# Output projection of a hybrid decoder layer: the residual's second norm is multiplied out on ScalarE, one block later in its queue, in place of VectorE

## The chip, the cores and the metric

The kernel runs on all 8 cores of one Trainium2 chip, the same program on each with its own 2048 token rows. The metric is the device time of the slowest core in microseconds (us). A change of less than 2% of it counts as no change.

## The reference, cut to what matters

Two sequences of 8192 tokens of width 1024 go through one decoder layer. A token mixer (retention heads and latent attention) ends in a projection with `w_o`; then come a sandwich norm, a gated feed-forward layer and a gated embedding:

```
def rmsnorm(x, w):
    y = x * lax.rsqrt(jnp.mean(x * x, axis=-1, keepdims=True) + EPS)
    return y * w

mix = token_mixer(xn, ...)                  # ends in concat(ret_out, mla_out) @ w_o
h = h + rmsnorm(mix, post_mix_norm)         # the residual
hn = rmsnorm(h, pre_ffn_norm)               # what the feed-forward layer reads
ff = (silu(hn @ w_gate) * (hn @ w_up)) @ w_down
h = h + rmsnorm(ff, post_ffn_norm)
...
```

The change lies between `mix` and `hn`.

## The kernel before, in words

Each core owns 16 blocks of 128 rows. The program is written by hand, one instruction stream for each engine, with semaphores between them; nothing reorders it. The stages are: 1, projections of all tokens; 2, attention; and then a block of code that holds two things in a row, the *mix* (output projection, both norms, functions ending in `_mix`) and *stage 4* (feed-forward layer, output). TensorE (PE) goes on from the one to the other with no barrier.

In the mix, every engine runs over the 16 blocks i. What belongs to one block is spread over several turns of the loops:

- PE, `pe_mix`: 16 matmuls of block i with `w_o` (L1141) into one of two pairs of PSUM banks, signal `p_mx`. Then `turn(i-3)`, 8 transposes (L1132) of the normed rows HN of block i-3. `turn(j)` waits until HN of block j is written (`v_hn` before the change) and until the PSUM bank it writes has been read by `turned(j-2)` (`v_hT`). The matmuls of block i+1 stand behind `turn(i-3)`.
- ScalarE (ACT), `act_mix`: sum of squares of the projected block i (L1161) and its root (L1163, signal `a_rm`); then `stat_h(i-2)`, the same for the residual of block i-2 (L1154, L1156, signal `a_rh`), which waits for the residual (`g_h`).
- VectorE (DVE), `dve_mix`: reciprocal of the root (L1191), then the projected block times that factor and the norm's weights into TM (L1195, signal `v_mx`); `norm_h(i-2)`, that is the reciprocal for the residual (L1176) and the residual HX times it, written as bf16 into HN (L1180, signal `v_hn`); and `turned(i-4)` (L1186), which copies the transposed rows out of PSUM, times `pfn`, into HT (signal `v_hT`). It waits for the transposes (`p_hT`) and for the store of the block two earlier out of the same HT (`d_hn`).
- GpSimd (POOL), `pool_mix`: the input rows HX plus TM (L1212), which makes the residual in HX, signal `g_h`. After block 15 it issues the loads of `w_down` (L1492, 11 of them).
- SyncE (SP), `sp_mix`: issues the store of the residual into `hs` (L1110), the load of the input rows of block i+3 (L1100, five buffers HX), and the store of HT of block i-3 into `hnd` (L1104).

After the mix, PE runs stage 4's gate and up matmuls (L1320, L1322), 16 for each of 22 column groups fc. From the third group on it waits for DVE's product of the group two earlier (L1443), and on DVE these stand behind the last `turned(15)`.

Of the kernel before, what the change touches and what calls it, by code (L numbers as in the profile page):

```python
# [10 lines left out]
AF = mybir.ActivationFunctionType  # L11
ALU = mybir.AluOpType
# [6 lines left out]
NOWN = 16  # L19
# [46 lines left out]
def build_program():  # L66
# [31 lines left out]
    out = nc.dram_tensor("out", [NOWN * 128, D], F32, kind="ExternalOutput").ap()  # L98
# [6 lines left out]
    def sem(name):  # L105
        return es.enter_context(nc.semaphore(name))
# [950 lines left out]
    def at_bf(off, cols):  # L1057
# [7 lines left out]
    NHX = 5  # L1065
# [6 lines left out]
    d_x3 = [sem("d_x3_%d" % i) for i in range(NHX)]  # L1072
    d_hs = [sem("d_hs%d" % i) for i in range(NHX)]
    d_hn = [sem("d_hn%d" % i) for i in range(2)]
    p_mx, a_rm, v_mx, g_h, a_rh, v_hn, p_hT, v_hT = (sem("p_mx"), sem("a_rm"), sem("v_mx"), sem("g_h"), sem("a_rh"),
                                                     sem("v_hn"), sem("p_hT"), sem("v_hT"))

    def own(ib):
        return slice(ib * 128, (ib + 1) * 128)
# [4 lines left out]
    def st_h(i):  # L1084
        return stat[:, 16 + (i % 4) * 4:20 + (i % 4) * 4]
# [7 lines left out]
    def sp_mix(e):  # L1093
        e.dma_start(out=bc_post, in_=post_mix_norm.partition_broadcast(128)).then_inc(d_m3, 16)

        def rows(i):
            if i >= NHX:
                e.wait_ge(d_hs[i % NHX], 16 * (i // NHX))
                e.wait_ge(v_hn, i - NHX + 1)
            e.dma_start(out=HX[i % NHX], in_=x_all[i * 512:i * 512 + 128, :]).then_inc(d_x3[i % NHX], 16)  # L1100

        def turned(i):
            e.wait_ge(v_hT, i + 1)
            e.dma_start(out=hnd[own(i), :], in_=HT[i % 2]).then_inc(d_hn[i % 2], 16)  # L1104

        for i in range(3):
            rows(i)
        for i in range(NOWN):
            e.wait_ge(g_h, i + 1)
            e.dma_start(out=hs[own(i), :], in_=HX[i % NHX]).then_inc(d_hs[i % NHX], 16)  # L1110
            if i + 3 < NOWN:
                rows(i + 3)
            if i >= 3:
                turned(i - 3)
            if i == 8:
                e.wait_ge(d_hn[0], 32)
                e.wait_ge(d_hn[1], 32)
                e.dma_start(out=hnq, in_=hnd[0:512, :].rearrange("(b p) n -> p b n", p=128)).then_inc(d_hq, 16)
        for i in range(NOWN - 3, NOWN):
            turned(i)  # L1120

    def pe_mix(e):
        e.wait_ge(d_wo, 32)
        e.wait_ge(g_wo, 1)

        def turn(i):
            e.wait_ge(v_hn, i + 1)
            if i >= 2:
                e.wait_ge(v_hT, i - 1)
            tb = banks[4 + i % 2].bitcast(BF16)  # L1130
            for kc in range(8):
                ins = e.transpose(out=tb[:, kc * 128:(kc + 1) * 128], in_=HN[i % 2][:, kc * 128:(kc + 1) * 128], identity=ident)  # L1132
            ins.then_inc(p_hT, 1)

        for i in range(NOWN):
            if i >= 2:
                e.wait_ge(v_mx, i - 1)
            for half in range(2):
                c = slice(half * 512, (half + 1) * 512)
                for kc in range(8):  # L1140
                    ins = e.matmul(banks[2 * (i % 2) + half], lhsT=(rt3 if kc < 4 else mla3)[:, kc % 4, own(i)], rhs=w_o3[:, kc, c], start=(kc == 0), stop=(kc == 7))  # L1141
            ins.then_inc(p_mx, 1)
            if i >= 3:
                turn(i - 3)
        for i in range(NOWN - 3, NOWN):
            turn(i)

    def act_mix(e):
        ca.e = e

        def stat_h(j):
            e.wait_ge(g_h, j + 1)
            ca.settle()
            ca.mark(e.activation(out=junk, in_=HX[j % NHX], func=AF.Square, accum_out=st_h(j)[:, 0:1]))  # L1154
            ca.settle()
            e.activation(out=st_h(j)[:, 2:3], in_=st_h(j)[:, 0:1], func=AF.Sqrt, bias=epsc, scale=1.0 / 1024).then_inc(a_rh, 1)  # L1156

        for i in range(NOWN):
            e.wait_ge(p_mx, i + 1)
            ca.settle()  # L1160
            ca.mark(e.activation(out=junk, in_=pairs[i % 2], func=AF.Square, accum_out=st_m(i)[:, 0:1]))  # L1161
            ca.settle()
            e.activation(out=st_m(i)[:, 2:3], in_=st_m(i)[:, 0:1], func=AF.Sqrt, bias=epsc, scale=1.0 / 1024).then_inc(a_rm, 1)  # L1163
            if i >= 2:
                stat_h(i - 2)
        stat_h(NOWN - 2)
        stat_h(NOWN - 1)

    def dve_mix(e):
        cv.e = e  # L1170
        e.wait_ge(d_m3, 16)
        e.wait_ge(d_pf, 32)

        def norm_h(j):
            e.wait_ge(a_rh, j + 1)
            cv.mark(e.reciprocal(out=st_h(j)[:, 3:4], in_=st_h(j)[:, 2:3]))  # L1176
            if j >= 2:
                e.wait_ge(p_hT, j - 1)
            cv.settle()
            e.tensor_scalar(out=HN[j % 2], in0=HX[j % NHX], scalar1=st_h(j)[:, 3:4], scalar2=None, op0=ALU.mult).then_inc(v_hn, 1)  # L1180

        def turned(j):
            e.wait_ge(p_hT, j + 1)
            if j >= 2:
                e.wait_ge(d_hn[j % 2], 16 * (j // 2))
            e.tensor_tensor(out=HT[j % 2].rearrange("p (k t) -> p k t", k=8), in0=banks[4 + j % 2].bitcast(BF16).rearrange("p (k t) -> p k t", k=8),  # L1186
                            in1=pfn.unsqueeze(2).to_broadcast([128, 8, 128]), op=ALU.mult).then_inc(v_hT, 1)

        for i in range(NOWN):
            e.wait_ge(a_rm, i + 1)  # L1190
            cv.mark(e.reciprocal(out=st_m(i)[:, 3:4], in_=st_m(i)[:, 2:3]))  # L1191
            if i >= 2:
                e.wait_ge(g_h, i - 1)
            cv.settle()
            e.scalar_tensor_tensor(out=TM[i % 2], in0=pairs[i % 2], scalar=st_m(i)[:, 3:4], in1=bc_post, op0=ALU.mult, op1=ALU.mult).then_inc(v_mx, 1)  # L1195
            if i >= 2:
                norm_h(i - 2)
            if i >= 4:
                turned(i - 4)
        norm_h(NOWN - 2)  # L1200
        turned(NOWN - 4)
        norm_h(NOWN - 1)
        for i in range(NOWN - 3, NOWN):
            turned(i)

# [49 lines left out]
    def sp_stage4(e):  # L1255
        sp_mix(e)
        e.wait_ge(v_mx, NOWN)
        e.dma_start(out=bc_pf, in_=post_ffn_norm.partition_broadcast(128)).then_inc(d_m4, 16)
        e.dma_start(out=bc_ple, in_=ple_norm.partition_broadcast(128)).then_inc(d_m4, 16)

        def rows(n):
            if n >= 14:
                e.wait_ge(g_h2, n - 1)
            elif n >= 2:
                e.wait_ge(d_h2[n % 2], 16 * (n // 2))
            e.dma_start(out=HR[n % 2], in_=hs[own(n), :]).then_inc(d_hr[n % 2], 16)

        def last_rows(n, sem_):
            e.dma_start(out=H2B[n], in_=hs[own(n), :]).then_inc(sem_, 16)
            e.dma_start(out=EN[n], in_=end[own(n), :]).then_inc(sem_, 16)  # L1270

        hs_stored(e, NOWN)
        e.wait_ge(v_hn, NOWN)
        rows(0)
        rows(1)
        e.wait_ge(d_hn[0], 16 * 8)
        e.wait_ge(d_hn[1], 16 * 8)
        for q in range(4):
            e.wait_ge(p_gu, NFC * (q + 1))
            if q < 3:  # L1280
                e.dma_start(out=hnq, in_=hnd[512 * (q + 1):512 * (q + 2), :].rearrange("(b p) n -> p b n", p=128)).then_inc(d_hq, 16)
            else:
                e.wait_ge(d_es, 16 * 12)
                e.wait_ge(d_h2[0], 16 * 6)
                e.wait_ge(d_h2[1], 16 * 6)
                for n in range(NEAR):
                    last_rows(n, d_near[n // 3])
            for n in range(4 * q, 4 * q + 4):
                if n < 12:
                    e.wait_ge(g_h2, n + 1)  # L1290
                    e.dma_start(out=hs[own(n), :], in_=HR[n % 2]).then_inc(d_h2[n % 2], 16)
                    e.wait_ge(v_en, n + 1)
                    e.dma_start(out=end[own(n), :], in_=enb).then_inc(d_es, 16)
                if n + 2 < NOWN:
                    rows(n + 2)
        e.wait_ge(p_dn, NOWN)

        for n in range(NEAR, 12):
            last_rows(n, d_far[n - NEAR])
        for i in range(NOWN):  # L1300
            e.wait_ge(g_out, i + 1)
            e.dma_start(out=out[own(i), :], in_=H2B[i]).then_inc(d_out, 16)
        e.wait_ge(d_out, 16 * NOWN)
# [79 lines left out]
    def act_stage4(e):  # L1383
        act_mix(e)
        hs_stored(e, NOWN)
        e.wait_ge(v_hn, NOWN)
        for q in range(4):
            for fc in range(NFC):
                n = q * NFC + fc
# [212 lines left out]
```

## Time and profile before

| what | us |
|---|---|
| median of 3 runs | 1906.82 |
| lowest and highest of the 3 | 1905.29, 2036.31 |
| the profiled execution, own time | 1914.7 |
| its span on core 3, the slowest | 1913.1 |
| spans of the other cores in it | 1895.4 to 1912.9 |
| PE busy in that span | 1711.7 (89%) |
| VectorE, ScalarE, GpSimd busy | 881.5, 986.3, 465.0 |

The profile is one execution, and its span runs from the first to the last instruction of the slowest core; the 1.6 us between it and the execution's own time lie around it. Times within the span are us from its start. The mix takes about 1210 to 1330 of it. Busy times are means over stages with different limits, so a stage is read by its own rows.

### The profile page before, as it was taken

To read this page: it belongs to the slowest core of one execution; us is meant where nothing else is said; L and a number is where in the kernel's file an instruction comes from. 1 tells how busy PE (TensorE), PEld (TensorE's weight loads), DVE (VectorE), ACT (ScalarE), POOL (GpSimd) and SP (SyncE) were. 2 spreads that over 40 slices of the span, in tenths; PEclk is the share of its full clock that TensorE was granted. 3 is DMA by queue.
4 is the path that set the end of the run, shared out by engine and by line. 5 is a ranking of instruction groups with operands and counts; after the bars stand their busy time and mean duration, and the time that the engine had idled before them with its cause. 6 is when DMAs were issued, how large, how long until landed. Compare 5 with 4: busy or idle time off the path is not lost. (4 is left out here: it accounts for less than half of the span.)

```text
span 1913.1 us, 34840 instructions; the slowest of 8 cores (1895.4 to 1913.1 us)
## 1 busy us (share of the span) xinstructions
PE 1711.7 (89%) x11872; PEld 1063.5 (56%) x11872; DVE 881.5 (46%) x1716; ACT 986.3 (52%) x1474; POOL 465.0 (24%) x521
## 2 busy tenths in 40 slices
PE   0599999999949999999999999876999999999998
PEld 0255555555527888888888878432444444444433
DVE  0277677677657474275256332385122222121233
ACT  1445545545416888978978889533112122221243
POOL 2366656656440000000000310234001010010134
PEclk9999999999969999999999999876899999999999
DMA  8544444444160000000000736567713031130662
GB/s 210 179 112 111 112 110 112 111 110 111 24 84 2 2 2 2 2 2 2 1 2 2 121 50 104 147 209 169 145 28 133 1 109 51 28 132 1 176 220 111
DMA packets 55161, 159.56 MB, mean 83 GB/s; under 512 B 15408, under 2 KB 17456, under 8 KB 51760
## 3 DMA queue, kind: packets, MB, share of 16 engines
q1 hardware_dynamic: 35440, 116.11, 18.8%
q0 software_dynamic: 19552, 41.23, 13.7%
q8 instruction: 102, 1.67, 0.4%
q14 instruction: 67, 0.55, 0.1%
HBM read 162.37 MB, written 33.55 MB: 102 GB/s over the span
## 5 line engine op out<-in xcount | busy, mean ns | idle before, releaser
L984 ACT ACTIVATE arena<-ps 128x1024 bf16<-128x1024 f32 x576 | 534.5, 975 | 99.5 <-PE ps L945 72.4
L256 PE MATMUL ps<-arena 128*128 128x512 bf16 (+2 forms) x1920 | 378.2, 353 | 86.0 <-DVE arena L570 65.2
L945 PE MATMUL ps<-arena 128*128 128x256 bf16 (+1 forms) x2304 | 354.0, 266 | 13.3 <-ACT arena L984 10.9
L959 PE MATMUL ps<-arena 128*96 128x256 bf16 (+1 forms) x2304 | 335.9, 267 | 0.4 <-DVE arena L1035 0.4
L256 PEld LDWEIGHTS ps<-arena 128*128 128x128 bf16 x1920 | 183.6, 98 | 265.1 <-issue 103.4
L945 PEld LDWEIGHTS ps<-arena 128*128 128x128 bf16 x2304 | 207.8, 97 | 84.8 <-issue 44.2
L959 PEld LDWEIGHTS ps<-arena 128*96 128x96 bf16 x2304 | 248.5, 123 | 7.7 <-issue 1.4
L1031 DVE RECIPROCAL arena<-ps 32x256 f32<-32x256 f32 x64 | 112.2, 1753 | 172.3 <-PE ps L959 171.7
L1393 ACT ACTIVATE arena<-ps 128x512 f32<-128x512 f32 x88 | 52.6, 598 | 247.4 <-PE ps L1322 247.4
L1320 PE MATMUL ps<-arena 128*128 128x512 bf16 x704 | 173.1, 388 | 1.9 <-DVE arena L1463 1.7
L1443 DVE TENSOR_TENSOR arena<-arena,ps 128x512 bf16<-128x512 f32 x88 | 60.6, 689 | 243.4 <-ACT arena L1393 243.4
L1322 PE MATMUL ps<-arena 128*128 128x512 bf16 x704 | 171.5, 386 | 0.0
L1342 PE MATMUL ps<-arena 128*128 128x512 bf16 x704 | 154.5, 378 | 5.4 <-DVE arena L1443 5.4
L885 POOL DMA_DIRECT2D arena<-w_o x2 | 1.6, 784 | 504.2 <-PE ps L959 504.2
L1320 PEld LDWEIGHTS ps<-arena 128*128 128x128 bf16 x704 | 68.9, 98 | 91.9 <-issue 18.7
L1322 PEld LDWEIGHTS ps<-arena 128*128 128x128 bf16 x704 | 68.9, 98 | 88.6 <-issue 13.9
L1342 PEld LDWEIGHTS ps<-arena 128*128 128x128 bf16 x704 | 68.0, 97 | 88.6 <-issue 5.9
L719 POOL TENSOR_TENSOR arena<-arena 128x512 bf16<-128x512 f32 x64 | 81.9, 1280 | 121.7 <-DVE arena L534 121.6
L1398 ACT ACTIVATE arena<-ps 128x1024 bf16<-128x1024 f32 x16 | 16.4, 1024 | 127.9 <-PE ps L1342 127.9
L947 PE MATMUL ps<-arena 128*128 128x128 bf16 x512 | 81.8, 220 | 0.0
L1141 PE MATMUL ps<-arena 128*128 128x512 bf16 x256 | 75.6, 464 | 4.7 <-PEq L1045 3.4
L419 ACT ACTIVATE arena<-arena 128x1024 f32<-128x1024 f32 x64 | 67.0, 1047 | 15.5 <-DMA arena<-x_all 15.0
(202 smaller groups left out, 2125.2 us busy)
## 6 DMA issues: line engine op xcount, KB each, us to landing
arena<-x_all SPq DMA_DIRECT2D x80, 512.0 KB, 3.9
arena<-x_turned POOLq DMA_DIRECT2D x16, 1024.0 KB, 8.8
hs<-arena SPq DMA_DIRECT2D x28, 512.0 KB, 3.2
arena<-hs SPq DMA_DIRECT2D x28, 512.0 KB, 5.5
arena<-w_in SPq DMA_DIRECT2D x8, 1360.0 KB, 14.2
out<-arena SPq DMA_DIRECT2D x16, 512.0 KB, 2.6
end<-arena SPq DMA_DIRECT2D x12, 512.0 KB, 4.0
arena<-end SPq DMA_DIRECT2D x12, 512.0 KB, 13.8
```

Source lines behind the costliest of these rows:

```text
L256: ins = e.matmul(bank[:, 0:ncols], lhsT=xt[:, kc, t], rhs=w_in3[:, kc, c0:c0 + ncols], start=(kc == 0), stop=(kc == 7))
L419: e.activation(out=XS[n % 2], in_=XS[n % 2], func=AF.Square, accum_out=xss[:, n:n + 1]).then_inc(a_sx, 1)
L719: e.tensor_tensor(out=KB[s], in0=KT1[n % 2], in1=KT2[n % 2], op=ALU.add).then_inc(g_kb, 1)
L945: ins = e.matmul(ps[:, c0:c0 + n], lhsT=KTS[h % 3][:, blk * 128:(blk + 1) * 128], rhs=QT3[:, h % 2, q], start=True, stop=(kc < 2 * g))
L947: ins = e.matmul(ps[:, c0:c0 + 128], lhsT=ident, rhs=am3[:, blk - 8 * g, :], start=False, stop=True)
L959: ins = e.matmul(acc[0:96, 256 - n:256], lhsT=VS[h % 3][:, 4 * kc + j, :], rhs=PTS[t % 3][:, j * n:(j + 1) * n], start=(kc == 0 and j == 0 ...
L984: e.activation(out=PTS[t % 3][:, 0:n], in_=pairs[t % 2][:, 0:n], func=AF.Exp).then_inc(a_exp, 1)
L1031: cv.mark(e.reciprocal(out=rd[0:32, :], in_=acc[64:96, 0:256]))
L1141: ins = e.matmul(banks[2 * (i % 2) + half], lhsT=(rt3 if kc < 4 else mla3)[:, kc % 4, own(i)], rhs=w_o3[:, kc, c], start=(kc == 0), stop=( ...
L1320: e.matmul(banks[2 * (fc % 2)], lhsT=wg3[:, kc, f], rhs=hnq[:, :, kc, :], start=(kc == 0), stop=(kc == 7))
L1322: ins = e.matmul(banks[2 * (fc % 2) + 1], lhsT=wu3[:, kc, f], rhs=hnq[:, :, kc, :], start=(kc == 0), stop=(kc == 7))
L1342: ins = e.matmul(banks[4 + 2 * (b % 2) + half], lhsT=actT[:, fc, own(b)], rhs=wd3[:, fc, c], start=(fc == 0), stop=(fc == NFC - 1))
```

## The change

`norm_h` is cut in two. VectorE keeps the reciprocal (now `root_h`, signal `v_rh`). The multiplication of the residual goes to ScalarE as an activation of kind Copy with the reciprocal as its factor for each partition (signal `a_hn`, which takes the place of `v_hn` wherever that was waited for). On ScalarE `norm_h(i-3)` stands at the head of turn i, in front of the sum of squares of block i; the last three follow behind the loop.

```
@@ sp_mix, rows @@
-                e.wait_ge(v_hn, i - NHX + 1)
+                e.wait_ge(a_hn, i - NHX + 1)
@@ pe_mix, turn @@
-            e.wait_ge(v_hn, i + 1)
+            e.wait_ge(a_hn, i + 1)
@@ act_mix @@
+        def norm_h(j):
+            e.wait_ge(v_rh, j + 1)
+            if j >= 2:
+                e.wait_ge(p_hT, j - 1)
+            e.activation(out=HN[j % 2], in_=HX[j % NHX], func=AF.Copy, scale=st_h(j)[:, 3:4]).then_inc(a_hn, 1)
+
         for i in range(NOWN):
+            if i >= 3:
+                norm_h(i - 3)
             e.wait_ge(p_mx, i + 1)
...
             if i >= 2:
                 stat_h(i - 2)
+        norm_h(NOWN - 3)
         stat_h(NOWN - 2)
+        norm_h(NOWN - 2)
         stat_h(NOWN - 1)
+        norm_h(NOWN - 1)
@@ dve_mix @@
-        def norm_h(j):
+        def root_h(j):
             e.wait_ge(a_rh, j + 1)
-            cv.mark(e.reciprocal(out=st_h(j)[:, 3:4], in_=st_h(j)[:, 2:3]))
-            if j >= 2:
-                e.wait_ge(p_hT, j - 1)
-            cv.settle()
-            e.tensor_scalar(out=HN[j % 2], in0=HX[j % NHX], scalar1=st_h(j)[:, 3:4], scalar2=None, op0=ALU.mult).then_inc(v_hn, 1)
+            e.reciprocal(out=st_h(j)[:, 3:4], in_=st_h(j)[:, 2:3]).then_inc(v_rh, 1)
...
             if i >= 2:
-                norm_h(i - 2)
+                root_h(i - 2)
             if i >= 4:
                 turned(i - 4)
-        norm_h(NOWN - 2)
+        root_h(NOWN - 2)
         turned(NOWN - 4)
-        norm_h(NOWN - 1)
+        root_h(NOWN - 1)
```

VectorE's queue from the last product of the loop (block 15) to the end of the mix, before: each reciprocal of the residual's norm (L1176) is followed by the multiplication (L1180).

```order
L1195 SCALAR_TENSOR_TENSOR arena<-ps,arena 128x1024 [waits g_h,v_self]
L1176 RECIPROCAL arena<-arena 128x1 [waits a_rh]
L1180 TENSOR_SCALAR arena<-arena 128x1024 [waits p_hT,v_self]
L1186 TENSOR_TENSOR arena<-ps,arena 128x1024 [waits p_hT,d_hn1]
L1176 RECIPROCAL arena<-arena 128x1 [waits a_rh]
L1180 TENSOR_SCALAR arena<-arena 128x1024 [waits p_hT,v_self]
L1186 TENSOR_TENSOR arena<-ps,arena 128x1024 [waits p_hT,d_hn0]
L1176 RECIPROCAL arena<-arena 128x1 [waits a_rh]
L1180 TENSOR_SCALAR arena<-arena 128x1024 [waits p_hT,v_self]
L1186 TENSOR_TENSOR arena<-ps,arena 128x1024 [waits p_hT,d_hn1]
L1186 TENSOR_TENSOR arena<-ps,arena 128x1024 [waits p_hT,d_hn0]
L1186 TENSOR_TENSOR arena<-ps,arena 128x1024 [waits p_hT,d_hn1]
```

The same stretch of VectorE's queue after the change, where the lines are those of the changed kernel (L1202 is L1195, L1187 the reciprocal, L1193 `turned`).

```order
L1202 SCALAR_TENSOR_TENSOR arena<-ps,arena 128x1024 [waits g_h,v_self]
L1187 RECIPROCAL arena<-arena 128x1 [waits a_rh]
L1193 TENSOR_TENSOR arena<-ps,arena 128x1024 [waits p_hT,d_hn1]
L1187 RECIPROCAL arena<-arena 128x1 [waits a_rh]
L1193 TENSOR_TENSOR arena<-ps,arena 128x1024 [waits p_hT,d_hn0]
L1187 RECIPROCAL arena<-arena 128x1 [waits a_rh]
L1193 TENSOR_TENSOR arena<-ps,arena 128x1024 [waits p_hT,d_hn1]
L1193 TENSOR_TENSOR arena<-ps,arena 128x1024 [waits p_hT,d_hn0]
L1193 TENSOR_TENSOR arena<-ps,arena 128x1024 [waits p_hT,d_hn1]
```

Only the TENSOR_SCALAR rows are gone; the order of the rest is kept.

ScalarE's queue from the last turn of the loop (block 15) to the end of the mix, before:

```order
L1161 ACTIVATE arena<-ps 128x1024 [waits p_mx,a_self]
L1163 ACTIVATE arena<-arena 128x1 [waits a_self]
L1154 ACTIVATE arena<-arena 128x1024 [waits g_h,a_self]
L1156 ACTIVATE arena<-arena 128x1 [waits a_self]
L1154 ACTIVATE arena<-arena 128x1024 [waits g_h,a_self]
L1156 ACTIVATE arena<-arena 128x1 [waits a_self]
L1154 ACTIVATE arena<-arena 128x1024 [waits g_h,a_self]
L1156 ACTIVATE arena<-arena 128x1 [waits a_self]
```

And after, where L1162 is the new multiplication, and L1169 and L1171 are the old L1161 and L1163.

```order
L1162 ACTIVATE arena<-arena 128x1024 [waits v_rh,p_hT]
L1169 ACTIVATE arena<-ps 128x1024 [waits p_mx,a_self]
L1171 ACTIVATE arena<-arena 128x1 [waits a_self]
L1154 ACTIVATE arena<-arena 128x1024 [waits g_h,a_self]
L1156 ACTIVATE arena<-arena 128x1 [waits a_self]
L1162 ACTIVATE arena<-arena 128x1024 [waits v_rh,p_hT]
L1154 ACTIVATE arena<-arena 128x1024 [waits g_h,a_self]
L1156 ACTIVATE arena<-arena 128x1 [waits a_self]
L1162 ACTIVATE arena<-arena 128x1024 [waits v_rh,p_hT]
L1154 ACTIVATE arena<-arena 128x1024 [waits g_h,a_self]
L1156 ACTIVATE arena<-arena 128x1 [waits a_self]
L1162 ACTIVATE arena<-arena 128x1024 [waits v_rh,p_hT]
```

The multiplication of a block stands in front of the sum of squares of the block three later, with a wait for VectorE's reciprocal (`v_rh`).

## Rows read from the trace of the kernel before

**Rows 1.** Waits in the mix, core 3: total us, times, longest

```profile
PE ps L1132 <- DVE arena L1186: 30.8, 9, 7.0
...
PE ps L1132 <- DVE arena L1180: 2.3, 1, 2.3
```

**Rows 2.** PE in order of time, core 3, one period: start, us

```profile
1272.44 1.01 PE L1132 MATMUL ps<-arena 128*128 128x128 bf16 x8 [2.90 <-DVE arena L1186]
1273.25 5.26 PE L1141 MATMUL ps<-arena 128*128 128x512 bf16 x16
...
1286.13 1.01 PE L1132 MATMUL ps<-arena 128*128 128x128 bf16 x8 [2.90 <-DVE arena L1186]
```

**Rows 3.** VectorE in order of time, core 3, block 10

```profile
1280.27 0.16 DVE L1191 RECIPROCAL arena<-arena 128x1 f32<-128x1 f32 x1 [2.34 <-ACT arena L1163]
1280.53 1.28 DVE L1195 SCALAR_TENSOR_TENSOR arena<-ps,arena 128x1024 f32<-128x1024 f32 x1
...
1281.99 2.86 DVE L1180 TENSOR_SCALAR arena<-arena 128x1024 bf16<-128x1024 f32 x1
1284.78 1.21 DVE L1186 TENSOR_TENSOR arena<-ps,arena 128x1024 bf16<-128x1024 bf16 x1
```

**Rows 4.** ScalarE in order of time, core 3, block 10: first and last

```profile
1278.66 1.02 ACT L1161 ACTIVATE arena<-ps 128x1024 bf16<-128x1024 f32 x1 [6.04 <-PE ps L1141]
...
1281.30 0.29 ACT L1156 ACTIVATE arena<-arena 128x1 f32<-128x1 f32 x1
```

**Rows 5.** GpSimd in order of time, core 3: blocks 10 and 15, w_down

```profile
1281.96 2.35 POOL L1212 TENSOR_TENSOR arena<-arena 128x1024 f32<-128x1024 f32 x1 [5.72 <-DVE arena L1195]
...
1315.29 2.34 POOL L1212 TENSOR_TENSOR arena<-arena 128x1024 f32<-128x1024 f32 x1 [3.29 <-DVE arena L1195]
...
1319.69 7.79 POOL L1492 DMA_DIRECT2D arena<-w_down x11
```

**Rows 6.** VectorE in order of time, core 3, end of the mix

```profile
1319.49 0.75 DVE L1180 TENSOR_SCALAR arena<-arena 128x1024 bf16<-128x1024 f32 x1
...
1338.38 1.23 DVE L1186 TENSOR_TENSOR arena<-ps,arena 128x1024 bf16<-128x1024 bf16 x1 [3.29 <-DMA hnd<-arena]
```

**Rows 7.** All of ScalarE by form, core 3: count, busy us, mean ns

```profile
L454 ACT ACT_TABLE_LOAD x16 | 20.5, 1283 | 1.2
...
L1154 ACT ACTIVATE arena<-arena 128x1024 bf16<-128x1024 f32 x16 | 16.7, 1044 | 2.8 <-POOL arena L1212 2.7
...
L439 ACT ACTIVATE arena<-arena 128x2720 bf16<-128x2720 f32 x4 | 10.1, 2554 | 17.8 <-DMA arena<-w_in 17.8
```

**Rows 8.** PE in order of time, core 4

```profile
1231.74 0.61 PE L1132 MATMUL ps<-arena 128*128 128x128 bf16 x8 [0.45 <-DVE arena L1180]
1232.18 3.62 PE L1141 MATMUL ps<-arena 128*128 128x512 bf16 x16
...
1279.15 0.61 PE L1132 MATMUL ps<-arena 128*128 128x128 bf16 x8 [3.69 <-DVE arena L1186]
...
1292.53 0.61 PE L1132 MATMUL ps<-arena 128*128 128x128 bf16 x8 [3.69 <-DVE arena L1186]
```

**Rows 9.** PE in order of time, core 3, end of the mix

```profile
1306.21 4.37 PE L1141 MATMUL ps<-arena 128*128 128x512 bf16 x16
...
1329.54 1.01 PE L1132 MATMUL ps<-arena 128*128 128x128 bf16 x8 [7.01 <-DVE arena L1186]
...
1340.34 2.26 PE L1320 MATMUL ps<-arena 128*128 128x512 bf16 x8 [0.18 <-DVE arena L1443]
```

**Rows 10.** Stores into hnd (L1104), core 3, all 16

```profile
DMA to landing us min/median/max: 2.1/2.9/12.3
```

**Rows 11.** Window 1235 to 1310, core 3: busy by engine, PE clock, DMA, GB/s

```profile
1235.00:1310.00 75.00, 60.15 (x271) 27.76 (x270) 56.50 (x55) 30.28 (x66) 23.78 (x11) 0.74 0.63 197
```

**Rows 12.** All engines in order of time, core 3, in stage 4

```profile
1433.02 2.35 POOL L1504 TENSOR_TENSOR arena<-arena 128x1024 f32<-128x1024 f32 x1 [14.33 <-DVE arena L1457]
1433.05 1.28 DVE L1463 SCALAR_TENSOR_TENSOR arena<-ps,arena 128x1024 f32<-128x1024 f32 x1
```

More of the change, by code:

```diff
@@ L1074, in build_program @@
     d_hn = [sem("d_hn%d" % i) for i in range(2)]
-    p_mx, a_rm, v_mx, g_h, a_rh, v_hn, p_hT, v_hT = (sem("p_mx"), sem("a_rm"), sem("v_mx"), sem("g_h"), sem("a_rh"),
-                                                     sem("v_hn"), sem("p_hT"), sem("v_hT"))
+    p_mx, a_rm, v_mx, g_h, a_rh, v_rh, a_hn, p_hT, v_hT = (sem("p_mx"), sem("a_rm"), sem("v_mx"), sem("g_h"), sem("a_rh"),
+                                                     sem("v_rh"), sem("a_hn"), sem("p_hT"), sem("v_hT"))
     def own(ib):
@@ L1272, in sp_stage4 @@
         hs_stored(e, NOWN)
-        e.wait_ge(v_hn, NOWN)
+        e.wait_ge(a_hn, NOWN)
         rows(0)
@@ L1385, in act_stage4 @@
         hs_stored(e, NOWN)
-        e.wait_ge(v_hn, NOWN)
+        e.wait_ge(a_hn, NOWN)
         for q in range(4):
```

## The prediction

> **What bounds the kernel now.** I read the page's busy times first: TensorE is busy 89% of the span, so a gain can only come from a stretch in which it is not. The window over the mix is one: from 1235 to 1310 its engines are all short of full, and the granted TensorE clock is 0.74 [rows 11]. The waits of that stretch say for whom TensorE waits: 30.8 us in 9 waits for VectorE's `turned` (L1186), and once 2.3 us for the multiplication L1180 itself [rows 1]. Then the order of time, engine by engine, for one period.
>
> The pattern repeats every two blocks: a transposition that waited starts at 1272.44 and the next such one at 1286.13, 13.69 us, so 6.85 us a block [rows 2]. On core 4 it is 1279.15 to 1292.53, 13.38 us [rows 8]. The ring that makes it is: the matmuls of block 10 end at 1273.25 + 5.26 = 1278.51 [rows 2]; ScalarE sums their squares from 1278.66 [rows 4]; VectorE takes the reciprocal at 1280.27, the product at 1280.53, a reciprocal, the multiplication L1180 at 1281.99 for 2.86 us, and only behind it `turned` at 1284.78, ending at 1285.99 [rows 3]; TensorE's `turn` starts 0.14 us later and block 12's matmuls follow it. The multiplication lies in the middle of the ring.
>
> Its price is a wait. With GpSimd idle it takes 0.75 us [rows 6]. In the loop it starts with GpSimd's addition (1281.96, 2.35 us [rows 5]) and ends 0.5 us after it.
>
> **The change, part by part.** VectorE loses 16 multiplications. Of 14 of them the 2.86 us lie in the ring or directly ahead of it. ScalarE gains 16. What one costs there has no row of its own: 1.04 us for the same size with a constant factor (L1154) from below, 2.55 us for 2720 columns with a factor for each partition (L439, the same kind of instruction) from above [rows 7]. I take 1.1, near the row of the same size.
>
> A rule speaks against this. The Trainium skill, ScalarE: Activation LUTs, section Rules for kernel authors, puts multiplications on VectorE and not on ScalarE, as VectorE is up to about three times faster. By it the move would cost 1.1 − 0.75 = 0.35 us for each of 16 blocks, 6 us more. The rows here have 2.86 against 1.1, because of GpSimd beside it; I go by them, and keep the rule as a rival.
>
> *The ring after.* `turned` now starts where the multiplication did, 1281.99, and ends at 1283.20; with the same 0.14 us `turn` starts at 1283.34, that is 4.83 us after the matmuls' end. Core 3 does 16 matmuls in 4.37 us without an idle stretch ahead [rows 9], core 4 in 3.62 [rows 8]. Core 4 goes from a turn's start to the matmuls in 1232.18 − 1231.74 = 0.44 us; scaled by 4.37/3.62 that is 0.53 on core 3. Two blocks then take 4.83 + 0.53 + 4.37 = 9.73 us on core 3 and 4.83 + 0.44 + 3.62 = 8.89 on core 4. That these matmuls run at the quick pace is an assumption: after waits of 2.9 us the block takes 5.26 [rows 2]. What is left to wait is about 0.1 us a block on core 3 and 0.5 on core 4, and after a wait of 0.45 us the block took 3.62, the quick pace [rows 8].
>
> *What is late next.* Block i's squares on ScalarE now stand behind the multiplication of block i−3, and that waits for VectorE's reciprocal of the turn before. ScalarE is through with its own sums at 1281.59 [rows 4]; the reciprocal's signal comes at about 1281.99, where L1180 started. So from one sum of squares to the next at least 3.33 + 1.1 = 4.43 us pass, under the 4.86 of core 3 and just under the 4.45 of core 4. `turn(i-3)` also waits for the multiplication, done 4.6 us after the matmuls' end, ahead of `turned`. SP waits for it before a load of input rows (`a_hn`), but its queue stands at `g_h` then, which comes 1.2 us later (1284.31 [rows 5]). Nothing else is queued behind the new wait.
>
> *Does `turned` wait for GpSimd in its turn?* It now lies beside the addition. A product of the same engine that reads PSUM took 1.28 us wholly inside such an addition, which kept its 2.35 [rows 12]. I cost it at nothing. If it waited as L1180 did, 2.86 − 0.75 = 2.11 us come back in each ring.
>
> *DMA.* 197 GB/s at a share of 0.63 [rows 11] are 313 GB/s at full share. At 6.85 us a block 197 GB/s are 1.35 MB, at least 4.3 us a block. That is 0.89 of 4.86 and hides, but on core 4 it leaves next to nothing. From below the cost is none; from above, 5.5 us a block if queueing stretches it.
>
> *The sum, on core 3.* First blocks: `turn(0)` waits 2.3 us for L1180 [rows 1]; the multiplication is 2.86 − 1.1 = 1.76 shorter: −1.7. From there to the matmuls of block 15 five pairs of blocks: 5 × (13.69 − 9.73) = −19.8. On core 4 it is 5 × (13.38 − 8.89) = −22.4.
>
> The end of the mix: block 15's matmuls end at 1310.58, and the third gate group, the first that waits for VectorE, starts at 1340.34, 29.76 us later [rows 9]. After the change, from the same zero: ScalarE starts block 13's multiplication at 1281.99 − 1278.51 = 3.48, and then sums of squares and multiplications alternate. A sum with its root takes 1.47 us, half of 1281.59 − 1278.66 [rows 4], the reciprocal with its signals about 0.35 (0.26 from start to start [rows 3], and 0.1). So block 15's multiplication ends at 3.48 + 1.1 + 2 × (1.47 + 0.35 + 1.1) = 10.4. VectorE's last reciprocal ends ahead of it, at 9.3; `turned(13)` follows and ends at 10.6, and the last `turn(15)` starts at 10.7, where it was 1329.54 − 1310.58 = 18.96. TensorE alone needs 1340.16 − 1329.54 = 10.62 us from there to the third group: 21.3. But `turned(15)` needs the store of block 13, issued at about 10.7, and by then the loads of `w_down` run: they start 2.05 us after the last addition [rows 5], so at about 7.9. Stores take 2.9 us in the median and 12.3 at most [rows 10]. From `turned(15)` to the third group it is 1340.34 − 1338.38 = 1.96 [rows 6, 9]. So the third group starts between 21.3 and 10.7 + 12.3 + 1.96 = 25.0, a gain of 8.5 to 4.8. The store falls into the flood of loads, so I take 12.3 and −4.8. From the third group on TensorE is busy and nothing changes.
>
> Together −1.7 − 19.8 − 4.8 = −26.3 on core 3, from 1914.7 to 1888.4; by core 4's pace −28.9. The median of the runs shown, 1906.82, lies 7.9 under the profiled execution, in which core 3 was 1.0% longer than most others, so the pace there should be between the two: −27.6, 1879.
>
> **The rivals.**
> 1. *More is gained*: the store is quick and the matmuls run at core 4's pace: −1.7 − 22.4 − 8.5 = −32.6, 1874; with every block at the matmuls' own 3.62 + 0.44 it would be −36.5, 1870. Against the latter: ScalarE's 4.43.
> 2. *A new limit at 5.5 us a block*: DMA queues, or matmuls at the slow 5.26 [rows 2] after short waits. Pairs of 11.0: −1.7 − 13.5 − 4.8 = −20.0, 1887. For it: the DMA share of 0.89. Against it: five buffers of rows.
> 3. *`turned` takes over the wait for GpSimd*: pairs of 9.73 + 2.11: −1.7 − 9.3 − 4.8 = −15.8, 1891. Against it: rows 12. The same comes out if the multiplication takes 2.55 us.
> 4. *Slower*: Copy lies in another function table than Square and Sqrt, and ScalarE loads a table twice a block, 2 × 1.283 us [rows 7]. From one sum of squares to the next it is then 4.43 + 2.57 = 7.0 us against 6.85 or 6.69: +1.5 to +3.1 over ten blocks, about +1 at the start, +0 to +3 at the end: about 1912. It decides once a load stands in the loop at all. Against it: the Copy of L439 shows no table load of its own among the groups.
> 5. *The price of the multiplication itself decides*, by the skill's rule above: +6, 1913. Against it: rows 3.
>
> **How the numbers follow.** My forecast, 1874 to 1885, gets 0.57; rival 1's far part, down to 1866, 0.10; rival 2 0.18; rival 3 0.07; rival 4 0.05; rival 5 0.03. The range 1868 to 1892 holds the forecast, rivals 2 and 3 and most of rival 1. About 2% is what a measurement of this kernel tells from no change: faster than 1868.7 only beyond rival 1's end, 0.06; slower than 1945 by more than any rival gives, 0.02; the rest 0.92.
>
> **What would show it.** Right: a regular step of 4.4 to 4.9 us between the sums of squares in place of 9.0 and 4.7; TensorE's waits for `turned` at a few us in total; `turned` at 1.21 us beside the addition; the multiplication at about 1.1 us on ScalarE with no table load; block 15's matmuls some 20 us earlier; and the end of the mix still ending with a wait for a store into `hnd`. Wrong: steps over 5.2 us, table loads in the loop, an addition on GpSimd that begins late because its input rows are late, or a third gate group that starts at the old 29.8 us after block 15.

## The result, and the profile after

The changed kernel takes 1874.99 us in the median (1872.7 to 1878.71) where the kernel before, run beside it, takes 1906.75: 31.8 us less, a ratio of 0.984 (95% interval 0.9826 to 0.9854). That is a gain, and by the bound of 2% it counts as no change. The forecast was 1879, with a range of 1868 to 1892. Later batches ran on other chips, and each has its own runs of the kernel before beside it. In some executions the cores of one die show a lower granted clock and the time is longer; the comparisons leave those out, and the kernel with the doubled multiplication is read by its undisturbed cores.

To see where the time went, I cut the mix of every core into two pieces by TensorE's timeline: the *loop*, from the first projection matmul (L1141) to the end of the last one, and the *end*, from there to the third group of gate matmuls (L1320 before, L1327 now). Means over the 8 cores, in us:

| kernel | loop | end | sum |
|---|---|---|---|
| before | 96.7 | 29.6 | 126.3 |
| changed | 72.0 | 21.3 | 93.3 |

The mix is 33.0 us shorter, the time 31.8. Cores 2 and 3 of the kernel before have the longest mix, 130.4 and 130.5; against the mean of the other six, 124.9, it is 31.7. So the change acts where it was made, and next to nothing is given back later. The rest of this section reads the profiled execution: 1872.7 us, span 1871.1 on core 5, the slowest. The waits of its mix come first (total us, times, longest):

```profile
PE ps L1132 <- ACT arena L1162: 13.4, 14, 3.8
DVE arena L1193 <- DMA hnd<-arena: 7.2, 2, 6.8
ACT arena L1162 <- DVE arena L1187: 7.2, 16, 0.7
POOL arena L1219 <- DMA arena<-x_all: 3.0, 2, 2.1
PE ps L1132 <- DVE arena L1193: 1.2, 2, 0.7
...
PE ps L1327 <- DVE arena L1450: 0.8, 1, 0.8
```

The new line numbers: L1162 is the multiplication on ScalarE (L1180 on VectorE before), L1187 the reciprocal that VectorE keeps, L1193 is `turned` (L1186), L1219 the addition on GpSimd (L1212). TensorE's 30.8 us of waiting for `turned` [rows 1] have become 1.2, and 13.4 for the multiplication. Of these, 7.8 are the last three turns, behind the loop. In the loop the waits are short, and TensorE's order of time shows it:

```profile
1211.88 8.75 PE L1141 MATMUL ps<-arena 128*128 128x512 bf16 x32 [3.41 <-PEq L1045]
...
1230.31 0.61 PE L1132 MATMUL ps<-arena 128*128 128x128 bf16 x8 [1.31 <-ACT arena L1162]
...
1252.98 0.61 PE L1132 MATMUL ps<-arena 128*128 128x128 bf16 x8 [0.53 <-ACT arena L1162]
1253.42 3.62 PE L1141 MATMUL ps<-arena 128*128 128x512 bf16 x16
1257.39 0.61 PE L1132 MATMUL ps<-arena 128*128 128x128 bf16 x8 [0.35 <-ACT arena L1162]
1257.84 3.62 PE L1141 MATMUL ps<-arena 128*128 128x512 bf16 x16
1261.97 0.61 PE L1132 MATMUL ps<-arena 128*128 128x128 bf16 x8 [0.52 <-ACT arena L1162]
...
1280.39 3.62 PE L1141 MATMUL ps<-arena 128*128 128x512 bf16 x16
...
1291.96 1.01 PE L1132 MATMUL ps<-arena 128*128 128x128 bf16 x8 [1.98 <-ACT arena L1162]
1294.95 1.01 PE L1132 MATMUL ps<-arena 128*128 128x128 bf16 x8 [1.98 <-ACT arena L1162]
...
1305.04 1.90 PE L1327 MATMUL ps<-arena 128*128 128x512 bf16 x8 [0.80 <-DVE arena L1450]
```

Two blocks take 1261.97 − 1252.98 = 8.99 us, where it was 13.69 on core 3 and 13.38 on core 4 [rows 2, 8]. Waits of 0.35 and 0.53 take the place of one of 2.90 or 3.69, and every block's matmuls take 3.62, where every second block took 5.26 on core 3 [rows 2] and the other six cores had 3.62 and up to 5.30 mixed. The window over the loop, busy us of PE, PEld, DVE, ACT and POOL, then the granted clock, DMA share and GB/s:

```profile
1235.00:1285.00 50.00, 44.75 (x269) 21.35 (x266) 30.02 (x44) 42.47 (x78) 26.34 (x12) 1.00 0.90 303
```

The granted clock is 1.00 here, the upper of its two levels (2.4 GHz) throughout, and 0.94 to 1.00 over the eight cores. The 0.74 of [rows 11] is not what to hold against it: in this same window the kernel before had 0.75 on cores 2 and 3 and 0.86 to 0.90 on the other six. TensorE is busy 90% of the stretch, ScalarE 85%, the DMA engines 90%: three are near full, and that limits what can still be had here.

The other engines in order of time, one block of the loop and the end of the mix:

```profile
1257.19 1.03 ACT L1169 ACTIVATE arena<-ps 128x1024 bf16<-128x1024 f32 x1
...
1258.79 0.16 DVE L1198 RECIPROCAL arena<-arena 128x1 f32<-128x1 f32 x1 [1.76 <-ACT arena L1171]
...
1259.06 1.28 DVE L1202 SCALAR_TENSOR_TENSOR arena<-ps,arena 128x1024 f32<-128x1024 f32 x1
...
1260.26 0.15 DVE L1187 RECIPROCAL arena<-arena 128x1 f32<-128x1 f32 x1
1260.39 1.23 DVE L1193 TENSOR_TENSOR arena<-ps,arena 128x1024 bf16<-128x1024 bf16 x1
1260.49 2.36 POOL L1219 TENSOR_TENSOR arena<-arena 128x1024 f32<-128x1024 f32 x1 [2.23 <-DVE arena L1202]
1260.57 1.15 ACT L1162 ACTIVATE arena<-arena 128x1024 bf16<-128x1024 f32 x1 [0.45 <-DVE arena L1187]
1261.62 1.01 ACT L1169 ACTIVATE arena<-ps 128x1024 bf16<-128x1024 f32 x1
...
1291.71 11.36 SPq L1104 DMA_DIRECT2D hnd<-arena  x3
1293.41 1.23 DVE L1193 TENSOR_TENSOR arena<-ps,arena 128x1024 bf16<-128x1024 bf16 x1
1301.46 1.23 DVE L1193 TENSOR_TENSOR arena<-ps,arena 128x1024 bf16<-128x1024 bf16 x1 [6.83 <-DMA hnd<-arena]
1303.08 1.22 DVE L1193 TENSOR_TENSOR arena<-ps,arena 128x1024 bf16<-128x1024 bf16 x1 [0.39 <-DMA hnd<-arena]
```

`turned` and the addition lie side by side at 1.23 and 2.36, and the multiplication runs beside both at 1.15. Behind VectorE's product only a reciprocal of 0.15 stands before `turned`, where the 2.86 of L1180 stood [rows 3]. The last three rows are `turned` of blocks 13, 14 and 15: the last two still wait for stores into `hnd` [rows 6], which the trace sums up as

```profile
DMA to landing us min/median/max: 2.0/4.7/9.7
```

against 2.1, 2.9 and 12.3 before [rows 10].

### The profile page after: what moved, and what is told of

The parts are those of the page before. It is cut to its first block and busy times, and to the rows that moved or that the text cites. A ratio compares the mean times of both kernels' runs of the same rounds, so it can differ in the third digit from the quotient of the medians.

```text
span 1871.1 us, 34840 instructions; the slowest of 8 cores (1862.5 to 1871.1 us)
## 1 busy us (share of the span) xinstructions
PE 1683.0 (90%) x11872; PEld 1053.0 (56%) x11872; DVE 843.5 (45%) x1700; ACT 1004.1 (54%) x1490; POOL 465.2 (25%) x521
## 5 line engine op out<-in xcount | busy, mean ns | idle before, releaser
L945 PE MATMUL ps<-arena 128*128 128x256 bf16 (+1 forms) x2304 | 353.6, 266 | 13.4 <-ACT arena L984 10.9
L1327 PE MATMUL ps<-arena 128*128 128x512 bf16 x704 | 168.8, 381 | 2.5 <-DVE arena L1470 1.7
L1329 PE MATMUL ps<-arena 128*128 128x512 bf16 x704 | 167.4, 378 | 0.0
L1349 PE MATMUL ps<-arena 128*128 128x512 bf16 x704 | 154.5, 378 | 5.4 <-DVE arena L1450 5.4
L1327 PEld LDWEIGHTS ps<-arena 128*128 128x128 bf16 x704 | 67.9, 97 | 89.7 <-issue 6.0
L1511 POOL TENSOR_TENSOR arena<-arena 128x1024 f32<-128x1024 f32 x16 | 37.6, 2353 | 148.3 <-DVE arena L1464 148.3
```

What stands on the lines that cost most here:

```text
L945: ins = e.matmul(ps[:, c0:c0 + n], lhsT=KTS[h % 3][:, blk * 128:(blk + 1) * 128], rhs=QT3[:, h % 2, q], start=True, stop=(kc < 2 * g))
L1327: e.matmul(banks[2 * (fc % 2)], lhsT=wg3[:, kc, f], rhs=hnq[:, :, kc, :], start=(kc == 0), stop=(kc == 7))
L1329: ins = e.matmul(banks[2 * (fc % 2) + 1], lhsT=wu3[:, kc, f], rhs=hnq[:, :, kc, :], start=(kc == 0), stop=(kc == 7))
L1349: ins = e.matmul(banks[4 + 2 * (b % 2) + half], lhsT=actT[:, fc, own(b)], rhs=wd3[:, fc, c], start=(fc == 0), stop=(fc == NFC - 1))
```

## The experiments

A ring is the chain of steps, through several engines, that leads from one instruction to its next turn; its length sets the time of a block. The theory at the start: the price of the old step was the wait of L1180 for GpSimd, in TensorE's ring, and not VectorE's own work of multiplying. The rivals: it was that work, or the store at the end, or it needed ScalarE. The first four kernels, up to the kernel before with its loads held back, ran beside the kernel before on one chip (1909.2 us there), the others on a second (1908.7).

**VectorE keeps the multiplication, but reads a PSUM tile too.** From the kernel before. A tile of ones is put into free PSUM banks once, and the multiplication becomes the product form that took 1.28 us beside an addition [rows 12]:

```
-            e.tensor_scalar(out=HN[j % 2], in0=HX[j % NHX], scalar1=st_h(j)[:, 3:4], scalar2=None, op0=ALU.mult).then_inc(v_hn, 1)
+            e.scalar_tensor_tensor(out=HN[j % 2], in0=pairs[3], scalar=st_h(j)[:, 3:4], in1=HX[j % NHX], op0=ALU.mult, op1=ALU.mult).then_inc(v_hn, 1)
```

> The kernel before, with the multiplication kept on VectorE, but as a product that reads a tile of ones from PSUM and the residual from SBUF. Theory (what left the ring was the wait for GpSimd's addition, not VectorE's own work): the instruction takes 1.28 us beside the addition instead of 2.86; a pair of blocks takes 3.48 + 1.20 + 1.21 + 0.14 + 0.44 + 3.62 = 10.1 us instead of 13.4, five pairs -16.5, the first blocks -1.6, the end of the mix -5 to -8: 1880 to 1884. Rival A (VectorE's own load is what counted, the wait is a by-product): the instruction is longer than the 0.75 us it needs undisturbed, so no gain: 1905 to 1915. Rival B (this form waits for GpSimd too): 2.9 us and 1905 to 1910.

Measured: 1882.47 (1881.0 to 1883.32), ratio 0.9849 (0.9818 to 0.988). Core 2 in order of time:

```profile
1257.27 0.61 PE L1132 MATMUL ps<-arena 128*128 128x128 bf16 x8 [2.00 <-DVE arena L1188]
...
1258.72 2.36 POOL L1214 TENSOR_TENSOR arena<-arena 128x1024 f32<-128x1024 f32 x1 [1.70 <-DVE arena L1197]
1258.75 1.28 DVE L1182 SCALAR_TENSOR_TENSOR arena<-ps,arena 128x1024 bf16<-128x1024 f32 x1
...
1267.37 0.61 PE L1132 MATMUL ps<-arena 128*128 128x128 bf16 x8 [2.00 <-DVE arena L1188]
```

The multiplication starts 0.03 us after the addition and ends inside it, at 1.28 in place of 2.86. Two blocks take 10.10 us. The mix is 99.4 us long (77.6 and 21.8), 26.9 under the kernel before, or 25.5 under its six quicker cores. So with the multiplication left on VectorE, and only its wait for GpSimd gone, most of the 33.0 (or 31.7) is had. The step to ScalarE brings the remaining 6.1 in the mix. In the ratios that part can't be told: the two intervals overlap.

**Half the addition.** From the kernel before. GpSimd adds columns 0 to 511 only, so half of the residual's addition is left out:

```
-            e.tensor_tensor(out=HX[i % NHX], in0=HX[i % NHX], in1=TM[i % 2], op=ALU.add).then_inc(g_h, 1)
+            e.tensor_tensor(out=HX[i % NHX][:, 0:512], in0=HX[i % NHX][:, 0:512], in1=TM[i % 2][:, 0:512], op=ALU.add).then_inc(g_h, 1)
```

> The kernel before, with GpSimd's addition cut to the first 512 of 1024 columns (half of the residual's addition is left out). Theory of the wait: the addition takes about 1.2 us instead of 2.35, the unchanged multiplication on VectorE about 1.7 instead of 2.86, a pair of blocks about 12.2 instead of 13.4: 5 to 10 us less in all, 1897 to 1902. Rival (the multiplication's 2.86 us are its own): it stays at 2.86 and the time within 2 us of 1907.

Measured: 1891.18, 1891.9 and 1897.27, ratio 0.9898 (0.9848 to 0.9947), two of the three below what was expected; mix 109.8 (83.1 and 26.7). Core 0:

```profile
1245.31 0.61 PE L1132 MATMUL ps<-arena 128*128 128x128 bf16 x8 [3.00 <-DVE arena L1186]
1245.75 3.62 PE L1141 MATMUL ps<-arena 128*128 128x512 bf16 x16
...
1255.91 0.61 PE L1132 MATMUL ps<-arena 128*128 128x128 bf16 x8 [2.00 <-DVE arena L1186]
1256.36 5.30 PE L1141 MATMUL ps<-arena 128*128 128x512 bf16 x16
...
1257.37 1.26 POOL L1212 TENSOR_TENSOR arena<-arena 128x512 f32<-128x512 f32 x1 [3.28 <-DVE arena L1195]
1257.40 1.78 DVE L1180 TENSOR_SCALAR arena<-arena 128x1024 bf16<-128x1024 f32 x1
```

L1180 follows the addition: its 1.78 is 0.52 more than the addition's 1.26, as 2.86 was 0.51 more than 2.35. Its length is a wait, and it goes with the length of GpSimd's instruction. But the time fell by more than these 1.1 us a pair of blocks explain: most blocks' matmuls now took 3.62 and not 5.30, and the granted clock of the window 1235 to 1285 was 0.97 on every core. That gain of the clock I had not counted.

The clock and the wait can be told apart within the kernel before. On core 5 there the matmuls went from 5.30 to 3.62 in the middle of the loop:

```profile
1269.42 0.61 PE L1132 MATMUL ps<-arena 128*128 128x128 bf16 x8 [3.68 <-DVE arena L1186]
1269.87 5.30 PE L1141 MATMUL ps<-arena 128*128 128x512 bf16 x16
...
1282.80 0.61 PE L1132 MATMUL ps<-arena 128*128 128x128 bf16 x8 [3.69 <-DVE arena L1186]
1283.24 3.62 PE L1141 MATMUL ps<-arena 128*128 128x512 bf16 x16
...
1294.49 0.61 PE L1132 MATMUL ps<-arena 128*128 128x128 bf16 x8 [1.99 <-DVE arena L1186]
```

The pair took 1282.80 − 1269.42 = 13.38 us at first and 1294.49 − 1282.80 = 11.69 then, by the same program: 1.69 us a pair are the clock. Counted from 11.69, both kernels above are shorter by the multiplication alone: with the PSUM tile 10.10, that is 1.59 less, where 2.86 − 1.28 = 1.58; with half the addition 10.61 (turns on core 0 at 1268.21 and 1278.82), that is 1.08 less, where 2.86 − 1.78 = 1.08.

**The multiplication twice.** From the changed kernel. ScalarE does it twice in a row into the same rows:

```
+            ca.mark(e.activation(out=HN[j % 2], in_=HX[j % NHX], func=AF.Copy, scale=st_h(j)[:, 3:4]))
+            ca.settle()
             e.activation(out=HN[j % 2], in_=HX[j % NHX], func=AF.Copy, scale=st_h(j)[:, 3:4]).then_inc(a_hn, 1)
```

> The changed kernel, with ScalarE's multiplication done twice in a row. Theory (after the change the ring through ScalarE sets the step: sum of squares, VectorE's reciprocal, product and reciprocal, multiplication, next sum of squares): 1.15 us and a wait for itself more in every step, 4.49 to about 5.7; 11 steps of the loop +13, the end of the mix +3 to +4: 1890 to 1894. Rival (TensorE or the DMA sets the step, ScalarE has room): under +6, 1875 to 1881.

Measured: 1906.98 in the median (1892.48 to 1915.47), ratio 0.9973 (0.9943 to 1.0003), so by the time it is a miss. In the profiled execution cores 6 and 7 are 12 to 25 us longer than the rest at a granted clock of 0.97, where the others have 0.98; their mix, 113.4 and 112.9, holds little of that. I read the mix of cores 0 to 5: 111.5 to 112.0, against 93.3. Core 0:

```profile
1260.72 1.15 ACT L1162 ACTIVATE arena<-arena 128x1024 bf16<-128x1024 f32 x1 [0.44 <-DVE arena L1189]
...
1261.97 1.15 ACT L1164 ACTIVATE arena<-arena 128x1024 bf16<-128x1024 f32 x1
...
1263.02 1.00 ACT L1171 ACTIVATE arena<-ps 128x1024 bf16<-128x1024 f32 x1
...
1263.37 0.61 PE L1132 MATMUL ps<-arena 128*128 128x128 bf16 x8 [1.59 <-ACT arena L1164]
```

The step is now 5.65 us (the sums of squares start at 1257.37, 1263.02, 1268.67). The mix grew by some 18.5, and 16 multiplications of 1.15 are 18.4. So after the change the step is set by a ring through this multiplication, and a microsecond there costs one for each block. Why two cores took longer still is not settled.

**The loads of `w_down` held back.** GpSimd issues them only when all stores into `hnd` have landed; once from the kernel before, once from the changed one:

```
         e.wait_ge(p_mx, NOWN)
+        e.wait_ge(d_hn[0], 16 * 8)
+        e.wait_ge(d_hn[1], 16 * 8)
         for k in range(0, NFC, 2):
```

> The kernel before, with the loads of w_down held back until the last store into hnd has landed. Theory (the end of the mix was long because stores into hnd fell among these loads): the waits for those stores go from 13.6 us to under 3, and the third gate group comes 21 to 23 us after block 15's matmuls instead of 29.8: -6 to -8, 1899 to 1901, if the down projection does not wait for w_down later. Rival (the end is long because VectorE's turn of block 14 is late itself): no more than -2.

> The changed kernel, with the loads of w_down held back until the last store into hnd has landed. Theory (the end of the mix is now set by TensorE and ScalarE, 20 to 21 us after block 15's matmuls, and the store of block 13 is late by 0.8 us only): 0 to -1 us. Rival (the store among the loads still costs several us, hidden by something else): -3 us or more, or slower if w_down then comes too late.

Measured: before, 1905.78 (1902.57 to 1906.9), ratio 0.9976 (0.9962 to 0.999), end of the mix 27.7 in place of 29.6; changed, 1878.89, 0.6 under the changed kernel there, ratio 0.9839 (0.9824 to 0.9854), end 21.1 in place of 21.7 on the same chip. The theory that these loads make the old end long falls in the main: it asked for 6 to 8 us, and 3.4 came, some 1.9 of them in the end of the mix. With the loads held, VectorE on core 0 of the first still waits 7.6 us in 3 for stores into `hnd`, where it was 12.5 in 3. The longest of them stands ahead of block 13's `turned`, and TensorE's last turn waits for that:

```profile
1325.90 1.22 DVE L1186 TENSOR_TENSOR arena<-ps,arena 128x1024 bf16<-128x1024 bf16 x1 [4.53 <-DMA hnd<-arena]
```

The store it waits for was issued at 1318.45, so it took 7.4 us without the flood of loads. Just ahead of it, at 1316.64 and 1317.54, GpSimd issued two loads that were not held, of `p_own` and `w_ple_proj`; in the window 1316 to 1327 GpSimd's queue took 55.9% of the DMA engines' time, and SyncE's, with the stores, 24.3%. That these loads kept the store is likely by this, and not shown: no run holds them back as well.

**The changed kernel again**, beside the next ones:

> The changed kernel again, on the chip of the three below, as their measure: 1873 to 1877.

Measured: 1879.06, 1879.53 and 1885.25, above what was expected, ratio 0.9856 (0.9839 to 0.9872); mix 94.7.

**TensorE turns one block later.** From the changed kernel, to take the ring through TensorE away and leave that through ScalarE:

```
-            if i >= 3:
-                turn(i - 3)
-        for i in range(NOWN - 3, NOWN):
+            if i >= 4:
+                turn(i - 4)
+        for i in range(NOWN - 4, NOWN):
             turn(i)
```

> The changed kernel, with TensorE's transposition of a block one turn later (block i-4 behind the matmuls of block i). Theory (the step of 4.49 us is set by two rings: one through ScalarE and VectorE alone, from one sum of squares to the next, 4.43; one that also goes through transposition and matmuls, 8.99 for two blocks): the second ring is cut, the first stays: TensorE still waits about 0.4 us a block, now for nothing but PSUM, the step becomes 4.43, less than 1 us in all, within 1.5 us of the changed kernel. Rival (TensorE's wait for the multiplication is what costs): the step falls to TensorE's own 4.06, -5 us.

Measured: 1877.15 (1874.46 to 1878.6), ratio 0.9832 (0.9819 to 0.9846), mix 92.9. Core 0:

```profile
1258.97 3.61 PE L1141 MATMUL ps<-arena 128*128 128x512 bf16 x16 [0.35 <-DVE arena L1202]
1259.05 1.15 ACT L1162 ACTIVATE arena<-arena 128x1024 bf16<-128x1024 f32 x1 [0.44 <-DVE arena L1187]
1260.10 1.01 ACT L1169 ACTIVATE arena<-ps 128x1024 bf16<-128x1024 f32 x1
...
1264.51 1.00 ACT L1169 ACTIVATE arena<-ps 128x1024 bf16<-128x1024 f32 x1
```

The sum of squares starts every 4.41 us in place of 4.43 and 4.56 in turn. TensorE no longer waits for the transposed rows, but now for PSUM. So two rings of nearly the same length hold the changed kernel: one falls, the other stays. The loop is shorter (69.6), the end longer (23.3), as one more turn lies there; the intervals overlap, so no gain can be claimed.

**The multiplication behind the next sum of squares.** The kernel above, with ScalarE's wait for VectorE's reciprocal covered: it multiplies block i−3 between the root of block i and the squares of the residual of i−2, and VectorE puts `turned` ahead of the residual's reciprocal:

```
@@ act_mix @@
-            if i >= 3:
-                norm_h(i - 3)
             e.wait_ge(p_mx, i + 1)
...
             e.activation(out=st_m(i)[:, 2:3], in_=st_m(i)[:, 0:1], func=AF.Sqrt, bias=epsc, scale=1.0 / 1024).then_inc(a_rm, 1)
+            if i >= 3:
+                norm_h(i - 3)
@@ dve_mix @@
-            if i >= 2:
-                root_h(i - 2)
             if i >= 4:
                 turned(i - 4)
+            if i >= 2:
+                root_h(i - 2)
```

> The same, and on ScalarE the multiplication stands behind the sum of squares and the root of the next block instead of ahead of them, on VectorE the copy out of PSUM ahead of the residual's reciprocal. Theory (both rings are cut): ScalarE needs 1.41 + 1.06 + 1.43 = 3.9 us a block without a wait, TensorE 4.06, the DMA at 0.90 of 4.49 about 4.05: the step becomes 4.1 to 4.3, -2 to -4 us over the loop, +0.5 to +1 at the end: 1 to 3.5 us under the changed kernel. Rival (the DMA queues set the step already): input rows come late on GpSimd, the step stays over 4.4, and nothing is gained or up to 2 us lost.

Measured: 1874.87 in the median (1873.3 to 1875.86), ratio 0.9821 (0.9806 to 0.9836), against 0.9856 (0.9839 to 0.9872) for the changed kernel on the same chip: the best of all, by 4.7 us in the medians there. The interval overlaps with that of the changed kernel's first measurement on another chip. The mix is 91.6, 3.1 shorter. For some blocks the step is 3.86 (sums of squares on core 4 at 1257.61 and 1261.47). Then GpSimd runs out of input rows (core 4: in order of time, the window, the waits):

```profile
1261.47 1.01 ACT L1167 ACTIVATE arena<-ps 128x1024 bf16<-128x1024 f32 x1
...
1275.61 2.35 POOL L1219 TENSOR_TENSOR arena<-arena 128x1024 f32<-128x1024 f32 x1 [4.58 <-DMA arena<-x_all]
```

```profile
1235.00:1280.00 45.00, 41.42 (x248) 21.01 (x251) 27.02 (x41) 38.71 (x75) 24.96 (x11) 1.00 0.98 321
```

```profile
POOL arena L1219 <- DMA arena<-x_all: 21.5, 6, 10.0
```

The DMA engines are at a share of 0.98 here, and at no less on the other seven cores. Of GpSimd's 21.5 us of waiting for rows 10.0 lie ahead of the first block, where all but 0.8 of them were a wait for VectorE's first product as well; the other 11.5 are in the loop, where the changed kernel has 2.0 on this core. So the transfers are likely the next bound, though no run made them lighter: at 321 GB/s the 1.36 MB of a block (303 GB/s by 4.49 us in the changed kernel) take 4.2 us.

## Why the prediction came out, step by step

*The place and the mechanism held.* The loss was the 2.86 us of L1180, which start with GpSimd's addition and keep `turned` back. The kernel with the PSUM tile shows it: VectorE still multiplies there, without the wait, and 26.9 of the 33.0 us go (25.5 of 31.7 by the six quicker cores). The half addition shows that this length follows GpSimd's. The Trainium skill, SBUF — State Buffer, section Who interferes with whom, says that a VectorE instruction in a mode with two ports and a GpSimd instruction lock each other out for a whole instruction. The rows agree with it (2.35 + 0.5, and 1.26 + 0.5). That L1180 runs in such a mode is inferred from that; the forms that read one operand from PSUM did not wait.

*First blocks*: −1.7 forecast. The first turn came 1227.23 − 1207.09 = 20.14 us after the first matmul on core 4 before, and now 1230.31 − 1211.88 = 18.43: −1.7.

*The pairs*: 8.89 forecast at core 4's pace and 9.73 at core 3's; measured 8.99, so 5 × (13.38 − 8.99) = −22.0 against −22.4. The matmuls ran at the quick 3.62 on every core. That was the assumption named there, and it came out on its better side. Core 3's pace had no part in it: it belonged to that execution, in which cores 2 and 3 had the lowest clock.

*ScalarE*: 1.1 taken, 1.15 measured, and 4.43 from sum to sum, as worked out. In the forecast this lay just under TensorE's 4.45, and in the trace the two rings do alternate: 4.43, 4.56. One detail missed: `turned` was to be the last to release TensorE, with the multiplication 0.1 us ahead of it. It is the other way round (1261.72 against 1261.62), since the multiplication first waits 0.45 for the reciprocal. From the matmuls' end (1253.42 + 3.62 = 1257.04) to the turn at 1261.97 it is 4.93 us, where 4.83 was forecast.

*The end of the mix is the term that was mis-sized.* I took −4.8 from the bounds −8.5 to −4.8, as the store that `turned(15)` waits for should fall among the loads and take 12.3 us. Block 15's matmuls end at 1280.39 + 3.62 = 1284.01. The last turn starts at 1294.95, 10.9 later (forecast 10.7), and the third group at 1305.04, 21.0 later in place of 25.0: −8.7. The store was issued behind `turned(13)`, which ended at 1294.64, and `turned(15)` started at 1303.08, 8.4 later and not 12.3. From there to the third group it is the forecast 1.96. Most of VectorE's waiting, 6.83 of 7.2 us, was for a store that the forecast left out, that of block 12 ahead of `turned(14)`; it was issued at 1291.71 and took 9.7. But TensorE had work of its own until 0.80 us before the third group, so these stores cost the end at most 0.8 and not the 25.0 − 21.3 = 3.7 that I took. The end lies even a little beyond the bound, as the gate matmuls ran quicker than the 10.62 of core 3: 1305.04 − 0.80 − 1294.95 = 9.3. I had laid the long store on the loads of `w_down` alone; with them held back one still took 7.4.

*The sum* with these terms, −1.7 − 22.0 − 8.7 = −32.4, answers to the mix's −33.0 and the time's −31.8. The forecast was −27.6. What came is the first form of rival 1 (−32.6, 1874: quick store and core 4's pace); 1875.0 lies at the lower edge of the forecast's own 1874 to 1885.

*The rivals.* Rival 2 (5.5 us a block) did not come: the DMA share was 0.90, forecast 0.89, and GpSimd waited for rows 3.0 us in all (5.6 at most on another core). Rival 3 did not come: `turned` kept 1.23 beside the addition. Rival 4 did not come: by its forms, ScalarE's instructions of the mix have no table load between the sums of squares; one stands ahead of the first and one at stage 4. Rival 5, by the rule of the Trainium skill, ScalarE: Activation LUTs, section Rules for kernel authors, that a multiplication belongs on VectorE, gave +6. The trace goes against it here, 1.15 in place of 2.86. That rule of the Trainium skill speaks of the rate for each element, up to about three times in bf16. Here the wait for another engine was the larger part; without it VectorE is the quicker in this trace too, 0.75 [rows 6] against 1.15. That ScalarE's price is real is shown by the doubled multiplication, +18.5 for 16 more.

*The clock's part.* Of the 13.38 − 8.99 = 4.39 us that a pair lost, 1.69 are the clock, by core 5 of the kernel before, and 2.70 the wait. The forecast held both in its 8.89, the clock as an assumption. *What stays open* is what raised the clock. In the runs with shorter waits most blocks took 3.62, but core 5 came to 3.62 with its wait unchanged (3.68, then 3.69); that shorter waits bring the clock is likely, and not shown.

## What to carry to other kernels

When an instruction's time in the loop is a multiple of its time alone (2.86 against 0.75), ask which engine's instruction it ends with: here it was a wait, and moving the work, or only giving it a form that reads PSUM, removed it. Before a move, write down the ring that each engine makes with its neighbours after it; when two come out within 0.1 us, as 4.43 and 4.45 here, the gain stops there: cutting one gave nothing that could be told, and cutting both 3.1 us of the mix. A transfer's time at its worst is no forecast for its next one: keep both ends, and ask what other work covers it.

## What the hardware showed that I had not expected

- *Which waits cost TensorE its clock is not read from the last wait alone.* In the half addition a wait of 3.00 us was followed by matmuls of 3.62 and one of 2.00 by matmuls of 5.30, on the same core; with the PSUM tile, 2.00 to 2.40 in every second block left all of core 2's at 3.62. On core 5 of the kernel before a wait of 3.68 was followed by 5.30 and the next long one, 3.69, by 3.62. From 1235 to 1285 the granted clock was 0.75 to 0.90 before, 0.97 with half the addition, 0.94 to 1.00 after the change.
- *Instructions of ScalarE were not lengthened by GpSimd's addition*: 1.15 us for the multiplication of f32 rows to bf16, beside it and beside `turned` (1260.57), and 1.15 behind the last addition (1293.55).
- *One core drew 321 GB/s* at a DMA share of 0.98 in the last experiment, and 303 at 0.90 in the changed kernel, while the seven others did the same work; in the former the eight cores drew 313 to 330.
- *Stores of a block into `hnd` land after 2.0 us at best and 9.7 at worst* on core 5 of the changed kernel; in the kernel before with later loads held back, one still took 7.4.
